# A causal convolution of width 4 that reads its input in PSUM, with the three-column overlap carried by GpSimd

## What was changed

For prompt tiles the copy into `xlw` and the halo are gone. ScalarE writes tap 3 with the bias into `acc` from the bank as before, and then copies the bank's last three columns into `convh` (or, in a stream's last stage, into the state's staging tile). VectorE first adds the three columns `hc` that the stage before left (not in stages 0 and 4), then the three taps, each read from the bank and shifted by j columns: `acc[:, j:N] += w * bank[:, 0:N-j]`. The bank is free after the third tap instead of after ScalarE's two reads. GpSimd, after the conv, works out `hc` of the next stage from `convh` and the weights in five small operations in place of two copies. Sample tiles go as before.

```diff
-EMPTIES = {("act", "copy"): ("xl",), ...
+EMPTIES = {("dve", "conv"): ("xl",), ...
...
     def emptied(step, it, hf):
         if step == "xl":
-            return s["acc0"], rank["copy", it]
+            return s["conv"], convs(*it)
...
# ScalarE
-                act.activation(out=xlw_of(it)[:, :, 3:3 + L], in_=seg(b[:, 0:N], S), func=AF.Copy).then_inc(s["copy"], 1)
+                if S == SAMPLE:
...
+                    act.activation(out=xlws_v[:, :, 3:3 + L], in_=seg(b[:, 0:N], S), func=AF.Copy).then_inc(s["copy"], 1)
...
                 act.activation(out=acc_of(it), in_=b[:, 0:N], func=AF.Identity,
                                scale=CV[:, CW + 24 + c:CW + 25 + c],
                                bias=CV[:, CB + c:CB + c + 1]).then_inc(s["acc0"], 1)
+                if S != SAMPLE and not lasts(S):
+                    if not firsts(S):
+                        act.wait_ge(s["save"], R("save", S - 1, c))
+                    act.activation(out=CONVH[c], in_=b[:, N - 3:N], func=AF.Copy).then_inc(s["tail"], 1)
+                elif S != SAMPLE:
...
+                    act.activation(out=STP[:, 0:24].rearrange("p (r c) -> p r c", c=8)[:, :, c], in_=b[:, N - 3:N],
+                                   func=AF.Copy).then_inc(s["tail"], 1)
# VectorE
-                dve.wait_ge(s["halo"], R("halo", S, c))
-                dve.wait_ge(s["acc0"], R("copy", S, c))
...
+                    dve.wait_ge(s["tail"], tails[S, c])
...
+                elif not firsts(S):
+                    dve.wait_ge(s["save"], R("save", S - 1, c))
+                    dve.tensor_tensor(out=acc[:, 0:3], in0=acc[:, 0:3], in1=HC[c], op=ALU.add).then_inc(s["conv"], 1)
                 for j in (1, 2, 3):
...
-                    dve.scalar_tensor_tensor(out=acc_v, in0=xlw_v[:, :, 3 - j:3 - j + L],
-                                             scalar=CV[:, CW + k * 8 + c:CW + k * 8 + c + 1], in1=acc_v,
-                                             op0=ALU.mult, op1=ALU.add).then_inc(s["conv"], 1)
+                        dve.scalar_tensor_tensor(out=acc[:, j:N], in0=bank("xl", it)[:, 0:N - j], scalar=w,
+                                                 in1=acc[:, j:N], op0=ALU.mult, op1=ALU.add).then_inc(s["conv"], 1)
# GpSimd, step "save" of a prompt tile that doesn't end a stream
+                pool.wait_ge(s["tail"], tails[S, c])
+                pool.wait_ge(s["conv"], convs(S, c))
...
+                pool.tensor_tensor(out=HW[:, 0:3], in0=h, in1=w[:, 0:1].broadcast_to([128, 3]),
+                                   op=ALU.mult).then_inc(s["hc"], 1)
+                pool.tensor_tensor(out=HW[:, 3:5], in0=h[:, 1:3], in1=w[:, 1:2].broadcast_to([128, 2]),
+                                   op=ALU.mult).then_inc(s["hc"], 1)
+                pool.tensor_tensor(out=HW[:, 6:7], in0=h[:, 2:3], in1=w[:, 2:3], op=ALU.mult).then_inc(s["hc"], 1)
+                pool.wait_ge(s["hc"], 4 * hcs[S, c] + 3)
+                pool.tensor_tensor(out=hc, in0=HW[:, 0:3], in1=HW[:, 3:6], op=ALU.add).then_inc(s["hc"], 1)
+                pool.wait_ge(s["hc"], 4 * hcs[S, c] + 4)
+                pool.tensor_tensor(out=hc, in0=hc, in1=HW[:, 6:9], op=ALU.add).then_inc(s["save"], 1)
```

More of the change, by code:

```diff
@@ L50 @@
 TWO_BANKS = ("gates", "o", "pgm", "f", "wp", "sc")
-EMPTIES = {("act", "copy"): ("xl",), ("act", "tgl"): ("gl",), ("act", "tml"): ("ml",), ("act", "tri"): ("gates",),
+EMPTIES = {("dve", "conv"): ("xl",), ("act", "tgl"): ("gl",), ("act", "tml"): ("ml",), ("act", "tri"): ("gates",),
            ("act", "xpcopy"): ("xp",), ("act", "tgp"): ("gp",), ("act", "tmp"): ("mp",), ("dve", "spg"): ("pg",),
@@ L87, in q2_slot, with firsts, lasts @@
     return 2 * c + 2 + S if S < 2 else base(S) + c + 2
+def firsts(S):
+    return S in (0, 4)
+def lasts(S):
+    return S in (3, 7, SAMPLE)
 def host(S, c, per=2):
@@ L107, in plan @@
             for step, eng in L_STEPS:
-                at(t + F[step] + late, eng, step, (S, c))
+                if S == SAMPLE or step != "halo" and (step != "save" or not lasts(S)):
+                    at(t + F[step] + late, eng, step, (S, c))
             t = q2_slot(S, c)
@@ L370, in build_program @@
     WKTS = sb("wks", [128, 12 * 128])
-    XLW = [sb("xlw%d" % i, [128, 515]) for i in range(2)]
+    HW = sb("hw", [128, 9])
+    HC = [sb("hc%d" % c, [128, 3]) for c in range(8)]
     XPW = sb("xpw", [128, 16 + 527])
@@ L449, in build_program @@
              "asq ars apow asc atr acp "
-             "halo xl copy acc0 save gl conv ml tgl tml sml xcb gates tri exp ti min a2 sqrt mul scan hst out "
+             "hwz halo xl copy acc0 tail hc save gl conv ml tgl tml sml xcb gates tri exp ti min a2 sqrt mul scan hst out "
              "xphalo xp xpcopy win psave pl gp mp tgp pg tmp smp spg add "
@@ L523, in build_program @@
             first_user.setdefault(chunk(step, it)[0], (step, it))
+    tails = {it: i + 1 for i, it in enumerate(it for st, it in order["act"] if st == "copy" and it[0] != SAMPLE)}
+    hcs = {it: i for i, it in enumerate(it for st, it in order["pool"] if st == "save" and it[0] != SAMPLE)}
+    n_prompt_copy = {c: rank["copy", (SAMPLE, c)] - c - 1 for c in range(8)}
     def shape(S):
@@ L536, in mg_of @@
         return (MGS if S == SAMPLE else MG[S % 2]).rearrange("p (k n) -> p k n", k=8)
-    def xlw_of(it):
-        t = XLWS if it[0] == SAMPLE else XLW[l_slot(*it) % 2]
-        return t.rearrange("p (s w) -> p s w", s=shape(it[0])[0])
+    xlws_v = XLWS.rearrange("p (s w) -> p s w", s=4)
     def xpw_of(S):
@@ L600, in res_done @@
         return (s["resd"], R("res", pi) - R("res", 29) + 1) if pi >= 29 else (s["resp"], R("res", pi))
[L602 to L606, removed]
     def pe_program(pe):
@@ L705, in pe_program @@
                 pe.wait_ge(s["hst"], R("out", S, 7))
-                pe.wait_ge(s["save"], R("save", S, 7))
+                if S == SAMPLE:
+                    pe.wait_ge(s["save"], R("save", S, 7))
+                else:
+                    pe.wait_ge(s["tail"], tails[S, 7])
                 pe.wait_ge(s["psave"], R("psave", S, 3))
@@ L768, in act_program @@
                 act.wait_ge(s["xl"], R("xl", S, c))
[L769 to L772, removed]
-                act.activation(out=xlw_of(it)[:, :, 3:3 + L], in_=seg(b[:, 0:N], S), func=AF.Copy).then_inc(s["copy"], 1)
+                if S == SAMPLE:
+                    if c:
+                        act.wait_ge(s["conv"], convs(S, c - 1))
+                        act.wait_ge(s["save"], R("save", S, c - 1))
+                    act.activation(out=xlws_v[:, :, 3:3 + L], in_=seg(b[:, 0:N], S), func=AF.Copy).then_inc(s["copy"], 1)
                 if back(l_list, it, 2):
@@ L783, in act_program @@
                                bias=CV[:, CB + c:CB + c + 1]).then_inc(s["acc0"], 1)
+                if S != SAMPLE and not lasts(S):
[3 more added lines that the diff above has]
+                elif S != SAMPLE:
+                    if S == 7:
+                        act.wait_ge(s["st"], R("st", 3))
+                    act.activation(out=STP[:, 0:24].rearrange("p (r c) -> p r c", c=8)[:, :, c], in_=b[:, N - 3:N],
+                                   func=AF.Copy).then_inc(s["tail"], 1)
             elif step == "xcb":
-                act.wait_ge(s["conv"], 3 * R("conv", *it))
+                act.wait_ge(s["conv"], convs(*it))
                 if back(l_list, it, 2):
@@ L913, in scans, with convs @@
         return n_scan[S, c]
+    n_conv, n = {}, 0
+    for step, it in order["dve"]:
+        if step == "conv":
+            n += 3 if it[0] == SAMPLE or firsts(it[0]) else 4
+            n_conv[it] = n
+    def convs(S, c):
+        return n_conv[S, c]
     states, n = {}, 0
@@ L959, in dve_program @@
                 nseg, L, N = shape(S)
-                xlw_v = xlw_of(it)
-                acc_v = seg(acc_of(it), S)
-                dve.wait_ge(s["halo"], R("halo", S, c))
-                dve.wait_ge(s["acc0"], R("copy", S, c))
-                for j in (1, 2, 3):
-                    k = 3 - j
-                    if j > 1:
-                        dve.wait_ge(s["conv"], 3 * R("conv", S, c) - 4 + j)
-                    dve.scalar_tensor_tensor(out=acc_v, in0=xlw_v[:, :, 3 - j:3 - j + L],
-                                             scalar=CV[:, CW + k * 8 + c:CW + k * 8 + c + 1], in1=acc_v,
-                                             op0=ALU.mult, op1=ALU.add).then_inc(s["conv"], 1)
+                acc = acc_of(it)
+                n = convs(S, c) - (3 if S == SAMPLE or firsts(S) else 4)
+                if S == SAMPLE:
+                    dve.wait_ge(s["acc0"], R("copy", S, c))
+                else:
+                    dve.wait_ge(s["tail"], tails[S, c])
+                if S == SAMPLE:
+                    dve.wait_ge(s["halo"], R("halo", S, c))
+                elif not firsts(S):
+                    dve.wait_ge(s["save"], R("save", S - 1, c))
```

(38 more changed lines are left out.)

## What the kernel has to compute

```python
proj = rmsnorm(x, norm_mix) @ w_in
xl, gl, xp, gp, ml, mp = jnp.split(proj, SPLITS, axis=-1)

def causal_conv(x, state, w, b):            # x (B,T,C), w (4,C)
    z = jnp.concatenate([state, x], axis=1)  # 3 earlier frames in front
    y = sum(z[:, k:k + T] * w[k] for k in range(4)) + b
    return y, z[:, -3:]                      # the last 3 frames are an output too

xc, new_conv = causal_conv(xl, ...)
h, new_lru = rg_lru(xc, ...)                 # gates by matmul, then a scan over time
merged = sigmoid(ml) * h * silu(gl) + sigmoid(mp) * pool_out
x = x + merged @ w_out
x = x + sigmoid(rmsnorm(x) @ w_ple_gate) * (p @ w_ple);  y = rmsnorm(x)
```

## Where the time went without the edit

| what | us |
|---|---|
| time, median of 3 runs (lowest, highest) | 1047.91 (1047.83, 1049.3) |
| profiled execution, its own time | 1047.32 |
| span of its slowest core | 1045.7 |
| TensorE busy (PE) | 961.9 (92%) |
| VectorE busy (DVE) | 835.4 (80%) |
| ScalarE busy (ACT) | 788.6 (75%) |
| GpSimd busy (POOL) | 499.5 (48%) |

### One profiled run, no edit

How to read it: one execution, slowest core, us unless ns; L and a number is a source line. 1 busy time by engine, 2 the same in 40 slices (tenths; PEclk the granted TensorE clock), 3 DMA queues, 4 the chain that set the end, 5 groups by cost and what they waited for, 6 DMA issues and landing times.

```text
span 1045.7 us, 20791 instructions; the slowest of 8 cores (1039.1 to 1045.7 us)
## 1 busy us (share of the span) xinstructions
PE 961.9 (92%) x4663; PEld 443.5 (42%) x4663; DVE 835.4 (80%) x1231; ACT 788.6 (75%) x1299; POOL 499.5 (48%) x617
## 2 busy tenths in 40 slices
PE   3789897974899999999999999999999999999995
PEld 2334343431344445444444444445444444444442
DVE  4458887886568997899888998879988788877866
ACT  5579787875467878888878788878788778777743
POOL 3014342324345654565645465554665554545552
PEclk9889998996999999999999999999999999999998
DMA  8899885466676774676665685767666554555353
GB/s 232 206 232 247 243 230 160 152 192 205 143 203 173 205 219 139 173 184 202 197 164 165 177 208 144 188 176 198 180 189 162 155 167 135 146 162 160 105 136 127
DMA packets 186401, 187.70 MB, mean 179 GB/s; under 512 B 81243, under 2 KB 131675, under 8 KB 186281
## 3 DMA queue, kind: packets, MB, share of 16 engines
q1 hardware_dynamic: 184841, 183.74, 62.8%
q0 software_dynamic: 1440, 2.62, 1.6%
HBM read 142.45 MB, written 29.12 MB: 164 GB/s over the span
## 4 chain that ended last, share of the span: by engine, by line
PE 70%; ACT 7%; issue 7%; DVE 7%; SPq 4%; DMA 3%; POOL 1%; ACTq 0%; DVEq 0%; POOLq 0%
PE psum L626 44%; PE psum L688 10%; PE psum L678 10%; PE psum L698 2%; DVE wk L968 2%; PE psum L660 1%; PE psum L662 1%; SPq L1366 1%; PE psum L669 1%; SPq L1301 1%; DMA wpg<-w_in 1%; ACT wk L826 1%; ACT L852 1%; DVE wk L1054 1%; ACT wk L830 1%
## 5 line engine op out<-in xcount | busy, mean ns | idle before, releaser
L626 PE MATMUL psum<-ut,wr 128*128 128x512 bf16 x2816 | 648.2, 384 | 21.7 <-ACT wk L852 13.2
L626 PEld LDWEIGHTS psum<-ut,wr 128*128 128x128 bf16 x2816 | 275.8, 99 | 355.2 <-issue 41.1
L968 DVE SCALAR_TENSOR_TENSOR wk<-xlw,cvec,wk 128x512 f32<-128x512 f32 x192 | 179.4, 934 | 50.0 <-ACT wk L781 36.2
L678 PE MATMUL psum<-wout,mg 128*128 128x512 bf16 x512 | 118.2, 385 | 16.6 <-POOL mg L1247 16.6
L688 PE MATMUL psum<-wpg,u2t 128*128 128x512 bf16 x528 | 119.3, 379 | 2.5 <-DMA u2t<-u 2.5
L1263 POOL TENSOR_TENSOR xrt<-xrt 128x1024 f32<-128x1024 f32 x29 | 75.1, 2590 | 88.7 <-DVE xrt L1086 87.3
L1247 POOL TENSOR_TENSOR mg<-mg,wk 128x512 bf16<-128x512 bf16 x64 | 94.2, 1471 | 41.2 <-DVE wk L1061 40.6
L1148 POOL TENSOR_TENSOR stc<-stc,negh 128x1 f32<-128x1 f32 x66 | 63.9, 968 | 94.3 <-DVE stc L926 93.1
L1213 POOL TENSOR_TENSOR mg<-wk 128x512 bf16<-128x512 f32 x64 | 97.0, 1515 | 0.5 <-issue 0.5
L773 ACT ACTIVATE xlw<-psum 128x512 f32<-128x512 f32 x64 | 38.3, 598 | 78.0 <-PE psum L626 75.1
L678 PEld LDWEIGHTS psum<-wout,mg 128*128 128x128 bf16 x512 | 50.4, 99 | 78.6 <-issue 21.1
(11 more groups left out here) (174 smaller groups left out, 1526.6 us busy)
## 6 DMA issues: line engine op xcount, KB each, us to landing
wr<-win_bf SPq DMA_DIRECT2D x264, 256.0 KB, 3.3
xrt<-xp SPq DMA_DIRECT2D x31, 512.0 KB, 5.0
xs<-xp SPq DMA_DIRECT2D x30, 512.0 KB, 4.5
wpg<-w_in SPq DMA_DIRECT2D x30, 512.0 KB, 7.9
yp<-xrt SPq DMA_DIRECT2D x29, 512.0 KB, 3.7
win_bf<-wr SPq DMA_DIRECT2D x44, 256.0 KB, 7.2
xrt<-w_in SPq DMA_DIRECT2D x14, 512.0 KB, 8.7
xrt<-w_ple_gate SPq DMA_DIRECT2D x8, 512.0 KB, 4.3
```

The source lines that it names most:

```text
L626: mm = pe.matmul(b[:, 0:N], lhsT=wv[:, kc, :], rhs=ut_v[:, kc, :], start=(kc == 0), stop=(kc == 7))
L678: mm = pe.matmul(b, lhsT=mg_of(S)[:, kc, j * 128:(j + 1) * 128], rhs=wout_v[:, kc, hf * 512:(hf + 1) * 512], start=(kc == 0), stop=(kc == 7))
L968: dve.scalar_tensor_tensor(out=acc_v, in0=xlw_v[:, :, 3 - j:3 - j + L], scalar=CV[:, CW + k * 8 + c:CW + k * 8 + c + 1], in1=acc_v, op0=AL ...
```

## Timing with the edit

New time over old: 1.0067, so slower.

The change made the kernel slower: 1056.64 us against 1049.3 us in the medians of seven runs each, a ratio of 1.0067 with a 95% interval of 1.0056 to 1.0079, some 7 us. Ratios and intervals here leave out the runs in which one die was slow: without those the medians are 1048.3 us for the kernel before and 1056.3 us for the change, and in the later runs beside the experiments 1051.2 us for the kernel before. The profiled execution took 1057.99 us, its slowest core spanned 1056.4 us.

The account below looks back on a forecast made before the run. TensorE bounds 300 to 900 us, so nothing is gained there; about 18 start tiles could give 7 to 14 us, counted at a third to a half: 4.5 us, hence 1043.5 us, range 1035 to 1053 us.

Parts of the forecast that it names:

- That nothing would change where TensorE is saturated: 300 to 900 us, TensorE busy 597.83 of 600 us: savings on ScalarE or VectorE give nothing there.
- That the held bank could turn the sum round, for 1056 us: Projection's bank held some 3 us longer: TensorE waits 0.2 us in each of 64 tiles; chance of slower 0.23.
- That the start would give 4.5 us: About 18 tiles in the unsaturated start, 0.4 to 0.8 us each, 7 to 14 us; a third to half counted.
- That the taps would take 750 ns and the small copy 0.18 us: Per prompt tile: VectorE's taps from 939 towards 750 ns; ScalarE's three-column copy 0.18 us, replacing one of 598 ns.
- The addition of three columns at 0.2 us: VectorE, from the second tile on: a small addition of about 0.2 us, set against 0.57 us saved in three taps.
- That the conv's result would come about 0.7 us earlier: Per prompt tile, after ScalarE's and VectorE's savings: the conv's result comes about 0.7 us earlier.
- That GpSimd's extra work lies off the path: Five small GpSimd operations, about 2.5 us, roughly 1.5 us more per tile; harmless, GpSimd being busy 335 of 600 us.

## Looking back

### Why the prediction was wrong

The forecast was 4.5 us faster; the kernel became 7 us slower (1.0067, 1.0056 to 1.0079). The main cause is the time for which the PSUM bank of a projection is held: VectorE's taps now read the bank itself, and TensorE may write it again only after the third of them. From its first matmul to the end of its last reader, the median per prompt tile (stages 2 to 7, from the traces) rises from 3.4 us (ScalarE's write of tap 3) to 6.3 us (VectorE's third tap). The kernel's fixed plan hands the bank on 0.12 to 0.21 of a slot after the projection (a slot is the plan's time for one prompt tile, some 15 us here, so 2 to 3 us), and another matmul then stands before a bank that the conv still reads. Seven such handovers cost TensorE about 5 us behind 300 us (distances between its matmuls, less the usual 0.22 us, on the slowest core; 4.4 to 5.5 us on the six cores that could be read, and nothing in the kernel before). Four handovers of a neighbouring bank, given out in its place, cost 2.1 us; together they are nearly all of the 7.3 us lost from the 16th of the 64 prompt tiles to the last. One more matmul waits 0.27 us for the bank of a sample tile: the change holds these banks until the conv too, though that conv reads SBUF, so that sample tiles do not quite go as before.

When only the list of banks was changed so that those seven no longer met, 4.7 us came back (a ratio of 1.0022). The kernel before, given the change's list of banks alone, became 5 us slower (1.0047); given the longer hold as well, with every engine's work unchanged, 11 us (1.0108), so the hold by itself cost about 6 us.

Point by point:

- *That nothing would change where TensorE is saturated*, a term that the sum put at zero, is the step that failed. From 300 to 900 us TensorE's busy time falls from 597.83 to 592.62 us. That nothing the other engines save can help there is borne out: no tile behind the start gained time. It left out that they can still do harm, because TensorE depends on them for every bank.
- *That the held bank could turn the sum round, for 1056 us* was named as the strongest way to the other side, with about 3 us of longer hold (2.9 measured), and weighed too low. That its 1056 us meet the measured 1056.64 is luck: it was put as 0.2 us in each of 64 tiles, less 4.5 us, and is 0.1 to 1.8 us at a dozen places behind 300 us. The seven waits for the third tap lie one or two in each of stages 2 to 6; in the longest of them VectorE had a scaling of 1.28 us and a three-column addition of 1.12 us to do ahead of the taps.
- *That the start would give 4.5 us* was too much: 2.2 us, from the 4th prompt tile to the 16th. That the shorter work of ScalarE and VectorE gave them is not shown. These are TensorE's waits before projections from 77 to 224 us, in the kernel before and then in the changed one, each on its slowest core (until what ended them: us, times):

```profile
  issue: 15.7, 20
  ACT wk L852: 8.6, 2
  DVE sc L1133: 0.7, 1
```
```profile
  issue: 18.0, 28
  DVE wk L1008: 5.0, 3
  ACT wk L871: 4.1, 2
```

  The wait for ScalarE falls from 8.6 to 4.1 us, and 5.0 us for the third tap come in: the same bank takes back what was saved. ("issue" is idle time of the weight load, which overlaps these.) TensorE's granted clock in this stretch averaged 0.94 to 0.97 of full speed (2.4 GHz) on the eight cores before and 0.97 to 1.00 with the change, which could give the 2.2 us as well; no run separates the two.
- *That the taps would take 750 ns and the small copy 0.18 us* was right: 748 ns and 0.16 us. *The addition of three columns at 0.2 us* was too small: 0.45 us, and up to 1.18. It belongs to the hold, since the taps start behind it. *That the conv's result would come about 0.7 us earlier* was near: the third tap ends 6.3 us after the projection's first matmul, where it ended 7.2 us after it before (medians).
- *That GpSimd's extra work lies off the path* is borne out, though 2.5 us for five operations was too much: they take 1.6 us together (515, 260, 232, 278 and 287 ns), and GpSimd's total stays at 500 us. With one operation in place of five the kernel was no faster than with the change (1.0090, 1.0069 to 1.0111).

What is left: with the banks handed out later the kernel still stands 0.2% above the kernel before. The four neighbouring handovers remain in it and explain about 2 us; the gain of the start and a loss of about 2 us behind the last projections cancel. Of that loss the trace shows about 1 us: TensorE waits 2.4 us there for GpSimd's last merged tile, where it waited 1.4 us in the kernel before. The rest is open.

### What to carry to other kernels

When an operation stops copying out of PSUM and reads the bank itself, add the bank to the sum: hold time before and after, and which instruction takes that bank next. A saturated TensorE has no idle time to show for it beforehand, so read the margin from the trace as the distance between the end of a bank's last reader and the start of its next matmul. If a fixed plan hands banks out, it has to count the end of the last read, not its issue; that alone was worth 4.7 us here.

### What the runs showed of the hardware

The taps from SBUF (first row, the kernel before) had a mean of 934 ns; the second row is the change's addition of three columns (ns min/median/max).

```profile
L968 DVE SCALAR_TENSOR_TENSOR wk<-xlw,cvec,wk x192: 734/752/1758, 40.3 to 969.6; 128x512 f32<-128x512 f32 x192
```
```profile
L998 DVE TENSOR_TENSOR wk<-wk,hc x48: 143/304/1184, 58.2 to 978.1; 128x3 f32<-128x3 f32 x48
```

Worked out from the trace, the 100 taps that ran beside a GpSimd instruction took 1102 ns on average and the 92 others 751 ns; the taps from PSUM take 748 ns in either case. So nearly all of the saving per tap is not a faster read but the end of a conflict with GpSimd. The Trainium skill, "SBUF — State Buffer", section "SBUF: two separate sides", has VectorE and GpSimd share a pair of ports as an exclusive lock, which an operation of VectorE with two SBUF inputs also meets when the GpSimd operation reads SBUF; the trace agrees (1102 against 751 ns). The three-column addition reads SBUF twice; in the longest stall it ended 0.02 us after a GpSimd operation that had begun before it, and took 1.12 us where its fastest took 0.14.

The Trainium skill, "VectorE: DVE Perf Modes", section "Rules for kernel authors", leaves two ways for work on a matmul's output: to read PSUM at the plain rate, or to copy it to SBUF first for many operations. Here the rate from PSUM and the undisturbed rate from SBUF were the same (748 and 751 ns); what the copy bought was the bank, 2.9 us earlier.
